# RWKV-7 triangular solve: the identity added to the squared block on VectorE, and four of sixteen products of the last doubling left out

**Trace summary.** One profiled execution on the slowest core, in us unless ns is written; L12 is line 12 of the kernel. 1 busy time (PEld: TensorE's weight loads), 2 busy tenths in 40 slices (PEclk: granted clock), 3 DMA queues, 4 the chain that ended last, 5 costly groups with the idle time before them and its releaser, 6 DMA issues. The chain is left out here.

```text
span 4455.5 us, 81172 instructions
## 1 busy us (share of the span) xinstructions
PE 3875.2 (87%) x34104; PEld 2555.2 (57%) x34104; DVE 1641.3 (37%) x3904; ACT 981.8 (22%) x2310; POOL 220.7 (5%) x226
## 2 busy tenths in 40 slices
PE   5887879999879969999868788799998899599998
PEld 2664547777778833444336655577777787244443
DVE  1454544555532241111124545455554322411111
ACT  2222323333321110000032223233333211100000
POOL 0001100000000000111100011000000000011110
PEclk8998879999989979999989888899999899799999
DMA  6401000000032148999862000000000321489997
GB/s 240 153 4 35 32 19 19 17 18 3 3 107 71 64 165 309 395 393 398 309 250 108 6 33 33 33 5 17 19 2 3 113 66 64 168 338 392 397 396 302
DMA packets 86966, 612.49 MB, mean 137 GB/s; under 512 B 14132, under 2 KB 26420, under 8 KB 52292
## 3 DMA queue, kind: packets, MB, share of 16 engines
q1 hardware_dynamic: 74308, 584.15, 33.5%
q0 software_dynamic: 12288, 23.07, 2.4%
HBM read 581.46 MB, written 30.97 MB: 137 GB/s over the span
## 5 line engine op out<-in xcount | busy, mean ns | idle before, releaser
L2559 PE MATMUL ps<-expert_w,expert_xT 128*64 128x512 f32 x2048 | 458.0, 600 | 3.5 <-DVE expert_xT L2648 3.3
L2559 PEld LDWEIGHTS ps<-expert_w,expert_xT 128*64 128x64 f32 x2048 | 142.3, 138 | 288.9 <-issue 283.7
L1314 PE MATMUL ps<-merge_h_high,merge_w_high 128*128 128x320 f32 x768 | 261.4, 340 | 19.9 <-DVE merge_h_low L1378 19.9
L1007 PE MATMUL ps<-w_da,hT 128*128 128x384 f32 x640 | 229.1, 511 | 16.5 <-PEq L129 13.1
L1315 PE MATMUL ps<-merge_h_low,merge_w_high 128*128 128x320 f32 x768 | 239.3, 312 | 0.0
L1316 PE MATMUL ps<-merge_h_high,merge_w_low 128*128 128x320 f32 x768 | 238.9, 311 | 0.0
L2564 PE MATMUL ps<-expert_w,expert_xT 128*32 128x256 f32 x4096 | 234.3, 380 | 0.0
L2559 PE MATMUL ps<-expert_w,expert_hT_l 128*64 128x512 f32 x1024 | 226.8, 595 | 0.5 <-ACT expert_hT_l L2633 0.5
L1321 PE MATMUL ps<-yT,merge_w 128*128 128x320 f32 x768 | 222.1, 432 | 0.0
L1632 PE MATMUL ps<-hT,w_rw 128*128 128x320 f32 x640 | 211.6, 458 | 1.2 <-ACT rw_vt L1976 0.7
L2564 PEld LDWEIGHTS ps<-expert_w,expert_xT 128*32 128x32 f32 x4096 | 126.5, 110 | 128.8 <-issue 51.9
(11 more groups left out here) (433 smaller groups left out, 7006.9 us busy)
## 6 DMA issues: line engine op xcount, KB each, us to landing
expert_w<-in_w_expert SPq DMA_DIRECT2D x192, 2048.0 KB, 18.3
w_mod_ring<-in_w_mod SPq DMA_DIRECT2D x32, 1024.0 KB, 7.1
merge_w<-in_w_merge SPq DMA_DIRECT2D x48, 512.0 KB, 3.8
w_mod_first<-in_w_mod SPq DMA_DIRECT2D x8, 2048.0 KB, 13.5
w_ml<-in_w_ml SPq DMA_DIRECT2D x6, 2048.0 KB, 7.9
w_da<-in_w_da SPq DMA_DIRECT2D x8, 1536.0 KB, 6.8
w_rw<-in_w_rw SPq DMA_DIRECT2D x8, 1536.0 KB, 6.7
merge_w<-in_w_merge SPq DMA_DIRECT2D x48, 256.0 KB, 4.1
```

The source lines that it names most:

```text
L1007: m = nc.tensor.matmul(g.ps[:, bank_of(h, t), 0:3 * P], g.hT[:, k, tile(t)], w[:, k, :], start=k == 0, stop=k == KB - 1)
L1314: nc.tensor.matmul(bank, high[:, k], xh, start=q == 0 and k == 0, stop=False)
L2559: m = mm(g.ps[64 * n:64 * n + 64, bank, :], lhs, w[:, j, kk, 512 * n:512 * n + 512], start=first, stop=last)
```

**Old kernel.**

| | before |
|---|---|
| time, median of 3 runs | 4470.12 us (4458.2 to 4472.35) |
| profiled execution, time | 4457.38 us |
| its span | 4455.5 us |
| PE busy | 3875.2 us (87%) |
| PEld busy | 2555.2 us (57%) |
| DVE busy | 1641.3 us (37%) |
| ACT busy | 981.8 us (22%) |
| granted TensorE clock, mean | 0.931 |

**Reference program.**

```python
def rwkv_scan(S0, r, w, kk, kka, kt, v):
    def step(S, inp):
        r_t, w_t, kk_t, kka_t, k_t, v_t = inp
        sk = jnp.einsum('bhvk,bhk->bhv', S, kk_t)
        S = S * w_t[:, :, None, :] - sk[..., None] * kka_t[:, :, None, :] + v_t[..., None] * k_t[:, :, None, :]
        return S, jnp.einsum('bhvk,bhk->bhv', S, r_t)
```

**Change tried.**

`second` on VectorE adds the identity to the 64x64 blocks of N² that were copied to SBUF (256 columns of 128 partitions), into a new tile `near2_eye`. `third_power` makes the eight N⁴ products first, by themselves, and then the sixteen products of I + N with I + N², each now started afresh in PSUM. The 512-column product with the identity is gone. The copy of bank 1 (`thirds`) waits for the new semaphore. In the last `grow`, a chunk makes 12 of the 16 products: those are left out whose block nothing reads.

```diff
+        near2_eye = sb("rw_near2_eye", [P, 2, 2, RN])
...
                     m.then_inc(st.sq2_ready, 1)
+
+                def third_power(c):
+                    pe.wait_ge(st.sq2_taken, c + 1)
+                    for j, d, B in both_blocks:
+                        o = (2 * j + d) * RN
+                        m = mm(g.ps[hh[B], 2, o:o + RN], near2[hh[B], j, d, d], near2[hh[B], j, 1 - d, d], start=True, stop=True)
+                    m.then_inc(st.sq4_ready, 1)
                     pe.wait_ge(st.first_ready, c + 1)
                     if c:
                         pe.wait_ge(st.x_taken, XT * c)
-                    mm(g.ps[:, 1, :], g.c["ident"], flat(first[:]), start=True, stop=False)
-
-                def third_power(c):
-                    pe.wait_ge(st.sq2_taken, c + 1)
-                    for i, (j, d, B) in enumerate(both_blocks):
-                        low2, high2 = near2[hh[B], j, 1 - d, d], near2[hh[B], j, d, d]
-                        mm(to_x(j, 1 - d, d, B), first[hh[B], j, d, d], low2, start=False, stop=False)
-                        mm(to_x(j, d, d, B), low2, first[hh[B], j, d, d], start=False, stop=i >= 6)
-                        o = (2 * j + d) * RN
-                        m = mm(g.ps[hh[B], 2, o:o + RN], high2, low2, start=True, stop=True)
-                    m.then_inc(st.sq4_ready, 1)
-
-                def grow(of_y):
+                    pe.wait_ge(st.sq2_eye_ready, c + 1)
+                    for j, d, B in both_blocks:
+                        low2_eye = near2_eye[hh[B], j, 1 - d]
+                        mm(to_x(j, 1 - d, d, B), first[hh[B], j, d, d], low2_eye, start=True, stop=True)
+                        m = mm(to_x(j, d, d, B), low2_eye, first[hh[B], j, d, d], start=True, stop=True)
+                    m.then_inc(st.third_ready, 1)
+
+                def grow(of_y, last=False):
                     for j, d, B in both_blocks:
                         yy = of_y(j, d, B)
-                        mm(to_x(j, 1 - d, d, B), x_upper(j, d, B), yy, start=True, stop=True)
-                        m = mm(to_x(j, d, d, B), yy, x_upper(j, d, B), start=True, stop=True)
+                        if not last or d or B == d:
+                            m = mm(to_x(j, 1 - d, d, B), x_upper(j, d, B), yy, start=True, stop=True)
+                        if not last or not d or B == d:
+                            m = mm(to_x(j, d, d, B), yy, x_upper(j, d, B), start=True, stop=True)
                     m.then_inc(st.upd_ready, 1)
...
-                    grow(lambda j, d, B: Y[hh[B], i, 2 * j + d])
+                    grow(lambda j, d, B: Y[hh[B], i, 2 * j + d], i == NL - 1)
...
                 def thirds(c):
-                    act.wait_ge(st.sq4_ready, c + 1)
+                    act.wait_ge(st.third_ready, c + 1)
                     lane(s.copy(flat(XX[:]), g.ps[:, 1, :]), st.first3_taken)
...
+                def second(c):
+                    dve.wait_ge(st.sq2_taken, c + 1)
+                    if c:
+                        dve.wait_ge(st.third_ready, c)
+                    low2 = near2[:].rearrange("p j s d t -> p j (s d) t")[:, :, 1:3]
+                    eye = g.c["eye"].unsqueeze(1).unsqueeze(1).to_broadcast([P, 2, 2, RN])
+                    lane(v.tensor_tensor(near2_eye[:], low2, eye, ALU.add), st.sq2_eye_ready)
...
                 for c in range(M):
                     h, n, ahead = c // NC, c % NC, c + 1 < M
+                    second(c)
                     if ahead:
                         sums(c + 1)
                     fourth(c)
```

More of the change, by code:

```diff
@@ L1576, in rwkv_heads @@
                    "tok_ready", "tok_taken", "corner_half", "corner_ready", "corner_taken",
-                   "sq2_ready", "sq2_taken", "sq4_ready", "sq4_taken", "first3_taken", "upd_ready", "x_taken", "t_ready", "t_masked",
+                   "sq2_ready", "sq2_taken", "sq2_eye_ready", "third_ready", "sq4_ready", "sq4_taken", "first3_taken", "upd_ready", "x_taken", "t_ready", "t_masked",
                    "half_ready", "half_taken", "edge_ready", "f_ready", "scaled", "rhs_ready", "rhs_taken", "sk_ready", "sk_taken",
```

**Forecast.** TensorE was taken as the RWKV stage's limit, busy 444.5 of 480 us. Savings of about 3.0 us a chunk, 119 us in 40, less about a fifth for handovers, gave some 95 us net: 4375 us, range 4335 to 4418.

**After the run.** Change in run time: -0.59%.

| | before | changed |
|---|---|---|
| time, median of 12 runs | 4460.56 us (4442.49 to 4472.35) | 4432.64 us (4427.84 to 4439.67) |
| profiled execution, time | 4457.38 us | 4433.8 us |
| its span | 4455.5 us | 4432.0 us |
| mean granted TensorE clock of the span | 0.931 | 0.924 |
| PE busy | 3875.2 us | 3850.0 us |

The ratio is 0.9941 (95% interval 0.9926 to 0.9955): faster by 28 us, where 85 to 95 us had been forecast. VectorE took up 17 us, 40 additions of 0.43 us; TensorE gave up only 25 us of busy time.

A forecast was written before the change was run, and what follows sets the result against it.

The forecast's parts named there:

- a fifth given back to waits: RWKV chunks: about a fifth of the saving lost to handovers TensorE's work covered before, leaving some 95 us net.
- The sum itself: TensorE's list in each RWKV chunk: three savings together, about 3.0 us a chunk, 119 us in 40.
- The clock, which the prediction took as it stood: RWKV stage: TensorE's granted clock read as 0.98, with no change to it forecast.
- The step "1.3 us go": `third_power`: 24 products at 0.07 us like `grow`, instead of 0.125 us, take 1.7 us instead of 3.0.
- The identity product was put at 1.4 us: Identity product in each chunk: two records of 697 ns median, so removing it saves about 1.4 us.
- The four products were put at 0.28 us: Last `grow` of each chunk: leaving out four products saves 0.28 us, and the copies after it start that much earlier.
- the prediction's own rival for this step: `third_power`: accumulating products stay slow, so 1.7 us a chunk are left, about 4405 us; no separate chance given.
- its own way to end slower: `second` holds VectorE's list; TensorE waits over 3.3 us a chunk, about 4485 us; chance of slower 0.02.

**Why the prediction was wrong.**

The direction was right: the kernel became 28 us faster (4460.56 to 4432.64, ratio 0.9941). The size was not: 4375 us had been forecast, in a range of 4335 to 4418. TensorE's saving was forecast at 3.0 us a chunk, 119 us in 40, less a fifth given back to waits, from a start of 4470 us, the median of three runs (of twelve it is 4461). Two steps failed. The sum itself was too large: 71 of the 91 us between 119 and 28. The clock, which the prediction took as it stood, took the other 20.

**The sum was read from a chunk at a lower clock.** This is the main cause: at full clock the change saves TensorE 48 us, not 119. The step "1.3 us go" held that `third_power`'s 24 products, most of them accumulating, cost 0.125 us each and would cost 0.07 us in the form of `grow`. The 3.0 us behind it came from a stretch of granted clock 0.50; one chunk earlier, at 1.00, the same products took 1.71 us, which is 0.07 us each already. Their new order is worth 0.12 us, not 1.3. The identity product was put at 1.4 us, the sum of two overlapping records; from its start to the next product's start it took 0.96 us, of which 0.11 us went to the products behind it. The four products were put at 0.28 us and were worth 0.23. Together 1.21 us a chunk, measured from one chunk's start to the next, 48 us in 40, instead of 119. Nor were the accumulating products slow for a reason that stays, the prediction's own rival for this step.

**The clock took 20 us of what was left, and no step of the prediction had it.** This is the gap between those 48 us and the 28 measured. In the two RWKV stages of the profiled executions the time at half clock rose from 57 to 111 us, while the stages became 26 us shorter; 48 less 26 is 22 us lost for 54 us more at half clock, and TensorE's time without work grew by no more than 1.3 us, so the loss is in the time in which it worked. The runs put the lower clock down to the loss of the identity product. The plainest evidence: a kernel with the change's new arithmetic and all sixteen products took 4454 us at a mean clock of 0.9205, and with one product of constants, which nothing reads, added in each chunk where the identity product had stood, it took 4450 us at 0.931. That is 0.96 us x 40 = 38 us of product added (34 us net, with the 0.11 us a chunk that the products behind it give back), and no time lost: in the profiled executions the time at half clock went from 136 to 22 us and the time without work stayed the same. Added to the changed kernel itself, where four products are left out, the same product cost 21 us, with the clock at 0.926 instead of 0.9235. So a 512-column product in the identity's place paid for itself, wholly in the one kernel and in part in the other, by keeping TensorE's clock up; taking the identity product away saved its time and cost part of the clock. The change with all sixteen products was worth 11 us (39 us at full clock), leaving out the four products alone 13 us (9 at full clock), and both together 28 us.

**The forecast of waits was wrong as well.** The prediction gave back a fifth of its sum to handovers from VectorE and ScalarE. In the first RWKV stage the five largest waits of TensorE are the same within 0.3 us before and after, and the new addition on VectorE (0.43 us) was waited for once, for 1.0 us. So its own way to end slower, that the addition holds VectorE's list up, did not occur either. That the gain is not lost in waits, a run showed as well: two products that nothing reads, put into a wait of 2.0 us in 6 of the 40 chunks, made the changed kernel 23 us faster (4409 us). The work behind the wait began no earlier (3.15 us after the products ahead of it, and 3.16 without), but the clock stayed at 1.00 where it had been 0.57.

The Trainium skill, "TensorE: Matmul & The Clock Gate", section What's actually happening, says that TensorE's clock has two states and that its recent activity decides between them. The rows here agree so far as they go: after the idle 2.02 us the next stretch ran at 0.57, and with the same time filled by products at 1.00.

Open is why the identity product's removal lowers the clock so often. In the kernel before, the stretch after the same wait also lost its clock, for a shorter time (0.89 over the 16 us from 818), and its clock was back before the identity product of that chunk began, as these rows of its windows and timeline show:

```profile
818.00:834.00 16.00, 13.38 (x209) 12.02 (x209) 5.82 (x15) 5.85 (x16) 0.00 (x0) 0.89 0.01 3
824.00:838.00 14.00, 12.69 (x195) 10.75 (x196) 2.92 (x10) 5.20 (x14) 0.00 (x0) 1.00 0.01 2
```

```profile
826.63 1.12 PE L1768 MATMUL ps<-rw_first,const 128*128 128x512 f32 x2
```

So the product is not simply what ends a fall. Nor is it settled why the unread product pays for itself wholly beside sixteen products in the last doubling and only in part beside twelve. Leaving out the four was worth 22 us without the identity product and 13 us with it, but the 95% interval of the whole change is 20 to 33 us and those of its two parts 3 to 15 and 4 to 18, so that difference is not shown. No run separated the product's length from its place or from the wait ahead of it.

**What to carry to other kernels.**

Before a duration is taken from a timeline, look at the granted clock of that very stretch, and price work on TensorE by the difference of two starts at clock 1.00: a busy share of 100% looks the same at either clock. When dense work is taken off TensorE, forecast the clock as well as the time, and after the run compare the time at half clock in the stage before looking for new waits. Where the clock falls after a known wait, a product that nothing reads, put into that wait, is a cheap way to test whether the clock is what costs the time, and here it was also faster.

**What the runs showed of the hardware.**

- The time of one and the same kernel moves with the clock it is granted: 25 runs of the kernel before lay between 4449.21 and 4473.96 us, with mean clocks from 0.932 down to 0.925, about 3.5 us for each 0.001.
- The clock fell after TensorE had been idle for 2.02 us: in the changed kernel it was 1.00 from 806 to 816 us and 0.57 from 818 to 834. With two products in that wait it was 1.00 from 813 to 831.
- Products that accumulate into a PSUM bank took about as long as products that start afresh: 24, of which 16 accumulate, in 1.71 us against 24 that all start afresh in 1.59 us, in another order, at the same clock.
